# A decoder step's tail: the first expert row added by the gather, the last two row stores issued by SyncE

## The chip, the core and the metric

The kernel runs on one core of a Trainium2 chip. The metric is the time of one execution on the device in microseconds (us); lower is better. Engines: PE (TensorE), DVE (VectorE), ACT (ScalarE), POOL (GpSimd) and SP (SyncE); SP and POOL issue the DMA transfers of this kernel, each on a queue of its own, and 16 DMA engines carry them.

## The reference, cut to what matters

One layer of a hybrid decoder for 1024 prompt tokens and 32 sample tokens of width 1024, all in float32. Attention gives `x`; then each token goes to two of 16 SwiGLU experts, and the weighted sum is added to its residual row and normalised:

```python
x = x + g_a * (mix @ w_out)
h2 = modulate(rms_norm(x, norm2_g), sh_m, sc_m)
x = x + g_m * hmoe(h2, ...)      # two experts per token, weighted
y = rms_norm(x, final_norm_g)
```

So at the end each token needs `x + (row of its first expert) + (row of its second expert)`, a norm over 1024 elements, and a store.

## The kernel before

The (token, expert) pairs are sorted by expert into blocks of 64 slots; two blocks make a step of 128 slots, and there are `STEPS` = 24 steps. A step `j` gathers its tokens (`gather_x`, POOL), turns them (PE), multiplies gate and up (`gate_up`), down (`down`), and DVE weighs the result into `y_rows[:, j % 2, :]` (`keep_y`, lines 2675 and 2677, for the prompt times `g_m` as well). POOL stores these 128 rows of 4 KB into the DRAM tensor `y_of_slot` (`store_rows`, line 911; 512 KB a step). Row 0 of `y_of_slot` is zero, and slot `s` is row `1 + s`.

The tail adds the rows back to the tokens. There are nine token tiles: 0 to 7 of 128 prompt tokens each, and 8 (`NT`) with the 32 sample tokens. `x1[:, i, :]` in SBUF holds the residual rows of tile `i`. For each tile, `gather_rows(i)` (POOL, line 917) issues two indirect gathers, one for the first expert's rows into `y_a[i]` and one for the second's into `y_b[i]`, by the row numbers in `slot_i`. Both count on the semaphore `s_yp[i]`, which is full at 32. `y_a` and `y_b` lie where the expert weights were. The tiles go in `TAIL_ORDER` = 0, 1, 2, 3, 8, 4, 5, 6, 7.

To start early, tiles 0 and 1 (`TAIL_EARLY`) gather only from steps 0 to 21, and tiles 2 and 3 (`TAIL_MIDDLE`) from steps 0 to 22; a pair that lies in a later step points at row 0, and its row is added by PE straight from `y_rows` with a matrix of ones and zeros (`token_hot`, `add_last_rows`, line 1609). The other tiles gather after row tile 23 has landed. POOL's program in the tail is written out by hand: gathers of tiles 0 and 1; store of row tile 22; wait until that has landed; gathers of tile 2; store of row tile 23; gathers of tile 3; wait until row tile 23 has landed; ten gathers for tiles 8, 4, 5, 6, 7.

The sums are split over two engines. Tiles 3, 4, 6 and 7 (`TAIL_PE`) are summed by PE in PSUM (`add_on_pe`, line 1604: a block of 128 x 1024 times the identity, two matmuls that run as four instructions): first `x1`, then, once both gathers have landed, `y_a` and `y_b`. Tiles 0, 1, 2, 5 and 8 are summed by DVE (`add_rows`, lines 2712 to 2722). Then for each tile in order ACT squares and sums (line 2100) and takes the root (line 2102), DVE takes the reciprocal and scales (lines 2728 and 2730), and SP stores the tile (line 770). The gathers of a queue are served in order; SP's output stores wait for `s_y_ready`.

Of the kernel before, what the change touches and what calls it, by code (L numbers as in the profile page):

```python
# [12 lines left out]
ALU = mybir.AluOpType  # L13
# [3 lines left out]
P = 128  # L17
# [6 lines left out]
NT = SEQ // P  # L24
TILES = NT + 1
# [17 lines left out]
STEPS = BLOCKS // 2  # L43
# [15 lines left out]
def rows(i):  # L59

    return P if i < NT else NS


def cols(i):

    return slice(i * P, i * P + rows(i))
# [3 lines left out]
TAIL_ORDER = (0, 1, 2, 3, NT, 4, 5, 6, 7)  # L70
TAIL_PE = (3, 4, 6, 7)
TAIL_EARLY, TAIL_MIDDLE = (0, 1), (2, 3)


def held_from(i):

    return P * (STEPS - 2 if i in TAIL_EARLY else STEPS - 1 if i in TAIL_MIDDLE else STEPS)
# [85 lines left out]
def hybrid_decoder_step(nc, place, a, a_out):  # L163
# [9 lines left out]
    y_of_slot = nc.dram_tensor("y_of_slot", (SLOTS + 1, D), F32, kind="Internal").ap()  # L173

    with ExitStack() as ctx:
# [3 lines left out]
        def sem(name):  # L179
            return ctx.enter_context(nc.semaphore(name))  # L180

        def sems(name, n):
            return [sem(f"{name}{i}") for i in range(n)]


        n_const = sum(w for _, w in place.values())
        const = sb("const", [P, n_const])

# [24 lines left out]
        def at(offset, *shape, r=P):  # L213
            n = int(np.prod(shape))
            assert offset + n <= END
            v = mem[0:r, offset:offset + n]
            if len(shape) == 1:
                return v
            names = "abcd"[:len(shape)]
            return v.rearrange(f"p ({' '.join(names)}) -> p {' '.join(names)}",  # L220
                               **{names[i]: shape[i] for i in range(1, len(shape))})
# [69 lines left out]
        s_x = sems("s_x_loaded", 3)  # L291
# [68 lines left out]
        x1 = at(X1, TILES, D)  # L360
# [63 lines left out]
        y_rows = at(G + 1536, 2, D)  # L424
        row_homes = [n * W_SLOT + k * D for n in range(4) for k in range(W_DOWN // D)] + [n * W_SLOT + W_DOWN + k * D for n in range(2) for k in range(2)]
        y_a = {i: at(row_homes[2 * p], D) for p, i in enumerate(TAIL_ORDER)}
        y_b = {i: at(row_homes[2 * p + 1], D) for p, i in enumerate(TAIL_ORDER)}
# [69 lines left out]
        s_y_rows = sem("s_y_rows")  # L497
# [46 lines left out]
        s_ys = sems("s_y_stored", 2)  # L544
# [4 lines left out]
        s_xs = sems("s_x_slots", 2)  # L549
        s_yp = sems("s_y_of_tile", TILES)  # L550
# [63 lines left out]
        def _(sp):  # L614
# [133 lines left out]
            def fetch_down(j):  # L748
                e, is_new = {}, {}
                for half in range(2):  # L750
                    e[half] = sp.value_load(expert_i[0:1, half, j:j + 1], min_val=0, max_val=NE - 1)
                    is_new[half] = sp.value_load(is_new_i[0:1, half, j:j + 1], min_val=0, max_val=1)
                if j >= 2:
                    sp.wait_ge(s_down, 2 * (j - 1))
                for half in e:
                    load_down(j, half, e[half], {"cond": is_new[half]})
# [5 lines left out]
            for j in range(2, STEPS):  # L762
                if j + 1 < STEPS:
                    fetch_gate_up(j + 1)
                fetch_down(j)

            for p, i in enumerate(TAIL_ORDER):
                sp.wait_ge(s_y_ready, p + 1)
                y = rows_of(a_out["y_sample"]) if i == NT else a_out["y_prompt"][0, i * P:(i + 1) * P, :]
                sp.dma_start(y, y_b[i][0:rows(i), :]).then_inc(s_yout, 16)  # L770
# [6 lines left out]
        def _(pool):  # L777
            own = Own(pool, s_own_pool)
# [130 lines left out]
            def store_rows(j):  # L909
                pool.wait_ge(s_y_rows, 2 * (j + 1))  # L910
                pool.dma_start(y_of_slot[1 + j * P:1 + (j + 1) * P, :], y_rows[:, j % 2, :]).then_inc(s_ys[j % 2], 16)

            def gather_rows(i):
                r = rows(i)
                for n, y in enumerate((y_a, y_b)):
                    at_pair = slot_i[0:r, n * TILES + i:n * TILES + i + 1]
                    pool.indirect_dma_start(y[i][0:r, :], None, y_of_slot[0:1 + held_from(i), :], bass.IndirectOffsetOnAxis(at_pair, axis=0)).then_inc(s_yp[i], 16)  # L917

            for j in range(STEPS):
# [9 lines left out]
            pool.wait_ge(s_gate_up, STEPS - 1)  # L929
            for i in TAIL_EARLY:  # L930
                gather_rows(i)
            store_rows(STEPS - 2)
            pool.wait_ge(s_gate_up, STEPS)
            pool.wait_ge(s_ys[0], 16 * (STEPS // 2))
            gather_rows(TAIL_MIDDLE[0])
            store_rows(STEPS - 1)
            gather_rows(TAIL_MIDDLE[1])
            pool.wait_ge(s_ys[1], 16 * (STEPS // 2))
            for i in TAIL_ORDER:
                if i not in TAIL_EARLY + TAIL_MIDDLE:  # L940
                    gather_rows(i)
# [7 lines left out]
        def _(pe):  # L949
            ident = K("ident")  # L950
            own = Own(pe, s_own_pe)
# [234 lines left out]
            for c in range(TILES):  # L1186
                r, at_c = rows(c), cols(c)
# [154 lines left out]
            def score_pair(u):  # L1342

                i, g, _, _ = unit_of(u)
                _, slot, second, _ = units[u]
                if u >= 2:
                    pe.wait_ge(s_row_min, u - 2 if slot == 1 and second else u)
                for s0 in range(0, P * (i + 1), 512):
                    w = min(512, P * (i + 1) - s0)
                    for n in range(2):  # L1350
                        mm = pe.matmul(psum[:, score_bank(u + n) + s0 // 512, 0:w], dq_t[kv(n), g, cols(i)], dk_t[kv(n), s0:s0 + w],  # L1351
                                       start=True, stop=True)
                        if s0 + w == P * (i + 1):
                            mm.then_inc(s_qk, 1)
# [247 lines left out]
            def add_on_pe(i, rows_to_add, first, last):  # L1602
                for c in range(2):
                    mm = pe.matmul(tail_banks(i)[:, c, :], ident, rows_to_add[:, c * 512:(c + 1) * 512], start=first, stop=last)  # L1604
                return mm

            def add_last_rows(i, q, first, last):
                for c in range(2):
                    mm = pe.matmul(tail_banks(i)[:, c, :], token_hot[i, q], y_rows[:, LAST_STEPS[q] % 2, c * 512:(c + 1) * 512],
                                   start=first, stop=last)  # L1610
                return mm
# [8 lines left out]
            for i in TAIL_EARLY:  # L1620
                add_last_rows(i, 1, False, True).then_inc(s_y_sum_pe, 1)
            add_last_rows(2, 1, True, True).then_inc(s_y_sum_pe, 1)
            for i in TAIL_PE:
                freed_by = {4: 0, 6: 1, 7: 2}
                if i in freed_by:
                    pe.wait_ge(s_y_sum, TAIL_DVE.index(freed_by[i]) + 1)
                add_on_pe(i, x1[:, i, :], True, False)
                if i in TAIL_MIDDLE:
                    add_last_rows(i, 1, False, False)
                pe.wait_ge(s_yp[i], 32)  # L1630
                add_on_pe(i, y_a[i], False, False)
                add_on_pe(i, y_b[i], False, True).then_inc(s_y_sum_pe, 1)


# [473 lines left out]
        def _(dve):  # L2108
            own = Own(dve, s_own_dve)
# [10 lines left out]
            for i in range(TILES):  # L2120
                dve.wait_ge(s_rstd, i // 3 + 1)
                x = x_in[i][0:rows(i), :]
# [31 lines left out]
            n = 0  # L2154
            for job, (i, s0, width) in enumerate(INDEX_JOBS):
                to = score[i][:, s0:s0 + width]
                for h in range(GQ):
# [3 lines left out]
                    x, w = relu_out[:, h, 0:width], iw[:, i, h:h + 1]  # L2161
# [242 lines left out]
            for c in range(TILES):  # L2404
                r = rows(c)
# [36 lines left out]
                else:  # L2442
                    dve.wait_ge(s_o, TILES)
                    for q, bank in enumerate((2, 3, 4, 7)):
                        s2 = state_in[:, 2 * q:2 * q + 2, :, :].rearrange("p b j v -> p (b j v)")
                        n = own.did(dve.tensor_tensor(s2, s2, psum[:, bank, :], ALU.add))
# [262 lines left out]
            def add_rows(i):  # L2709
                r = rows(i)  # L2710
                dve.wait_ge(s_yp[i], 32)
                x, y = x1[0:r, i, :], y_a[i][0:r, :]
                if i == NT:
                    own.wait(own.did(dve.tensor_tensor(y, y, y_b[i][0:r, :], ALU.add)))
                    own.wait(own.did(dve.tensor_tensor(y, y, gate_m[0:r, 1, :], ALU.mult)))
                else:
                    own.wait(own.did(dve.tensor_tensor(x, x, y_b[i][0:r, :], ALU.add)))
                last = dve.tensor_tensor(x, x, y, ALU.add)
                if i in TAIL_EARLY + TAIL_MIDDLE:
                    own.wait(own.did(last))  # L2720
                    dve.wait_ge(s_y_sum_pe, i + 1)
                    last = dve.tensor_tensor(by_bank(x), by_bank(x), tail_banks(i), ALU.add)
                last.then_inc(s_y_sum, 1)

            def norm_and_scale(i):
# [5 lines left out]
                                         ALU.mult, ALU.mult).then_inc(s_y_ready, 1)  # L2731

            add_rows(0)
            add_rows(1)
            norm_and_scale(0)
            add_rows(2)
            norm_and_scale(1)
            add_rows(NT)
# [33 lines left out]
```

## Time and profile before

| | |
|---|---|
| timed runs | 1114.16, 1114.83, 1116.91 us; median 1114.83 |
| the profiled execution | 1113.94 us, its span (first to last instruction) 1112.2 us |
| PE busy | 1050.9 us (94%) |
| DVE / ACT / POOL busy | 624.5 / 419.4 / 121.4 us |
| mean granted clock of PE | 0.976 of full speed (full is 2.4 GHz, the other level 1.2 GHz) |

The last matmul of the last expert step runs near 1065; the tail after it is some 45 us of the span. In the trace, times are counted from the span's start. "Share" of DMA is the mean busy share of the 16 DMA engines. A DMA's "time to landing" runs from the start of its issue until its semaphore has been counted up.

### The profile page before, as it was taken

To read this page: it belongs to the slowest core of one execution; us is meant where nothing else is said; L and a number is where in the kernel's file an instruction comes from. 1 tells how busy PE (TensorE), PEld (TensorE's weight loads), DVE (VectorE), ACT (ScalarE), POOL (GpSimd) and SP (SyncE) were. 2 spreads that over 40 slices of the span, in tenths; PEclk is the share of its full clock that TensorE was granted. 3 is DMA by queue.
4 is the path that set the end of the run, shared out by engine and by line. 5 is a ranking of instruction groups with operands and counts; after the bars stand their busy time and mean duration, and the time that the engine had idled before them with its cause. 6 is when DMAs were issued, how large, how long until landed. Compare 5 with 4: busy or idle time off the path is not lost.

```text
span 1112.2 us, 15233 instructions
## 1 busy us (share of the span) xinstructions
PE 1050.9 (94%) x4936; PEld 491.2 (44%) x4936; DVE 624.5 (56%) x1409; ACT 419.4 (38%) x956; POOL 121.4 (11%) x197
## 2 busy tenths in 40 slices
PE   4899989999999999888999999988999999999995
PEld 2564433344454544554555444444333333333332
DVE  1600799999899999849775434344142232223275
ACT  5421753640487542567887222121111111111122
POOL 0302000000000003320000000011011111111051
PEclk9999999999999999789999999989899999999999
DMA  8704517530500022537000121157579496468476
GB/s 338 258 7 100 227 38 265 180 129 0 110 5 1 1 74 84 166 109 161 1 1 24 60 79 57 57 195 303 226 259 396 180 405 240 184 246 320 153 243 262
DMA packets 72598, 170.89 MB, mean 154 GB/s; under 512 B 26591, under 2 KB 43095, under 8 KB 62153
## 3 DMA queue, kind: packets, MB, share of 16 engines
q1 hardware_dynamic: 57996, 122.84, 31.6%
q0 software_dynamic: 14528, 47.13, 12.1%
q8 instruction: 39, 0.64, 0.2%
q14 instruction: 35, 0.29, 0.1%
HBM read 237.25 MB, written 23.92 MB: 235 GB/s over the span
## 4 chain that ended last, share of the span: by engine, by line
PE 59%; DVE 4%; DMA 3%; issue 2%; ACT 1%; POOL 1%; SPq 0%; POOLq 0%; DVEq 0%; ACTq 0%
PE psum L1557 15%; PE psum L1446 10%; PE psum L1581 7%; PE psum L1073 5%; PE psum L1351 3%; PE psum L1396 3%; PE psum L1386 3%; PE psum L1053 2%; PE psum L1545 2%; DMA mem<-in_w_exp_up 1%; POOL mem L917 1%; DVE mem L2484 1%; PE psum L1604 1%; PE psum L1568 1%; DMA mem<-y_of_slot,slot_i 1%
## 5 line engine op out<-in xcount | busy, mean ns | idle before, releaser
L1557 PE MATMUL psum<-mem 128*64 128x512 f32 x768 | 172.1, 601 | 3.4 <-DMA mem<-in_w_exp_up 2.3
L1053 PE MATMUL psum<-mem 128*128 128x512 f32 (+1 forms) x384 | 147.9, 541 | 1.4 <-DVE mem L2139 0.8
L1073 PE MATMUL psum<-mem 128*128 128x512 f32 x320 | 140.7, 595 | 0.0
L1446 PE MATMUL psum<-mem 128*128 128x512 f32 x256 | 113.1, 596 | 0.6 <-issue 0.6
L2699 DVE TENSOR_TENSOR mem<-psum,mem 128x256 f32<-128x256 f32 x24 | 10.2, 424 | 164.1 <-ACT mem L2079 164.1
L1053 PEld LDWEIGHTS psum<-mem 128*128 128x128 f32 x384 | 71.8, 190 | 68.8 <-issue 58.8
L1557 PEld LDWEIGHTS psum<-mem 128*64 128x64 f32 x768 | 53.8, 138 | 103.7 <-issue 99.8
L1073 PEld LDWEIGHTS psum<-mem 128*128 128x128 f32 x320 | 60.0, 190 | 77.5 <-issue 76.2
L1581 PE MATMUL psum<-mem 128*64 128x512 f32 x384 | 87.6, 598 | 0.5 <-ACT mem L2088 0.5
L2235 DVE TENSOR_SCALAR_CACHE_REDUCE marks<-mem,top_try_low 128x384 uint16<-128x384 uint16 (+2 forms) x96 | 84.5, 942 | 0.6
L2235 DVE TENSOR_SCALAR_CACHE_REDUCE marks<-mem,top_try 128x384 bf16<-128x384 bf16 (+2 forms) x90 | 79.2, 942 | 0.5
L1446 PEld LDWEIGHTS psum<-mem 128*128 128x128 f32 x256 | 47.5, 190 | 56.9 <-issue 56.9
L2079 ACT ACTIVATE mem<-psum 128x256 f32<-128x256 f32 x24 | 9.2, 383 | 163.1 <-PE psum L1557 163.1
L2675 DVE SCALAR_TENSOR_TENSOR mem<-psum,mem 128x512 f32<-128x512 f32 x48 | 36.0, 750 | 53.1 <-PE psum L1581 50.6
L2484 DVE CUSTOM_DVE_ANT_0 mem<-psum,mem 128x1024 f32<-128x1024 f32 (+7 forms) x64 | 45.9, 754 | 26.6 <-PE psum L1351 26.4
L1944 ACT ACTIVATE mem<-mem,a_min 128x1024 f32<-128x1024 f32 (+7 forms) x64 | 49.3, 775 | 19.8 <-DVE a_min L2484 19.6
L2532 DVE TENSOR_TENSOR mem<-psum,mem 128x512 f32<-128x512 f32 (+1 forms) x18 | 12.4, 688 | 63.1 <-PE psum L1446 63.1
L1581 PEld LDWEIGHTS psum<-mem 128*64 128x64 f32 x384 | 25.5, 137 | 45.0 <-issue 41.7
L1351 PE MATMUL psum<-mem 64*128 64x512 f32 (+3 forms) x192 | 41.0, 534 | 4.6 <-DVE a_min L2484 3.1
L1386 PE MATMUL psum<-const,mem 128*128 128x128 f32 x288 | 39.6, 280 | 3.9 <-DVE mem L2493 3.9
L2163 DVE TENSOR_SCALAR mem<-mem,iw 128x512 f32<-128x512 f32 (+3 forms) x10 | 4.4, 436 | 67.1 <-ACT mem L1742 67.1
L1952 ACT ACTIVATE mem<-psum 128x512 f32<-128x512 f32 x72 | 38.9, 592 | 7.7 <-PE psum L1386 7.6
(422 smaller groups left out, 1454.8 us busy)
## 6 DMA issues: line engine op xcount, KB each, us to landing
mem<-in_w_exp_gate SPq DMA_DIRECT2D x48, 1024.0 KB
mem<-in_w_exp_up SPq DMA_DIRECT2D x48, 1024.0 KB
mem<-in_w_exp_down SPq DMA_DIRECT2D x48, 1024.0 KB
mem<-in_w_ada SPq DMA_DIRECT2D x24, 1024.0 KB, 14.9
y_of_slot<-mem POOLq DMA_DIRECT2D x24, 512.0 KB, 6.0
mem<-in_x_prompt SPq DMA_DIRECT2D x16, 512.0 KB, 5.3
mem<-in_w_in SPq DMA_DIRECT2D x3, 2048.0 KB, 7.7
h_rows<-mem POOLq DMA_DIRECT2D x8, 512.0 KB, 2.9
```

The source lines that it names most:

```text
L1053: mm = pe.matmul(bank[0:rows(i), 0:width], h_t[:, k, cols(i)], w[:, k, 0:width], start=(k == 0), stop=(k == KT - 1))
L1073: mm = pe.matmul(bank[:, 0:n_t], w[:, k, c0:c0 + P], h_t[:, k, t0:t0 + n_t], start=(k == 0), stop=(k == KT - 1))
L1351: mm = pe.matmul(psum[:, score_bank(u + n) + s0 // 512, 0:w], dq_t[kv(n), g, cols(i)], dk_t[kv(n), s0:s0 + w], start=True, stop=True)
L1386: t = pe.transpose(psum[:, 4 + m % 2, q * P:(q + 1) * P], x[:, b * P:(b + 1) * P], ident)
L1446: mm = pe.matmul(psum[0:r, 2 * (p % 2) + c, :], mix_t[:, k, cols(i)], w_out[:, k, c * 512:(c + 1) * 512], start=(k == 0), stop=(k == KT - 1))
L1557: mm = pe.matmul(psum[half_rows(half), 2 + u, :].rearrange("p (n f) -> p n f", n=2), x_slot_t[:, u, k, half_rows(half)], gate_up_w[2 * u + ...
L1581: mm = pe.matmul(psum[half_rows(half), 6 + c, :], hid_t[:, u, m, half_rows(half)], down_w[2 * u + half][:, m, c * 512:(c + 1) * 512], star ...
L1944: act.activation(x, x, ACT.Exp, scale=-1.0, bias=a_min[:, i, head:head + 1], accum_out=a_sum[:, i, head:head + 1]).then_inc(s_exp, 1)
L1952: act.activation(prob_t[m % 4], psum[:, 4 + m % 2, :], copy).then_inc(s_turn_kept, 1)
L2235: dve.tensor_scalar(marks[0:r, j % 2, 0:width].bitcast(values[j].dtype), values[j], cuts[0:r, j:j + 1], None, ALU.is_ge, ALU.add, accum_ou ...
L2484: dve.tensor_tensor_reduce(x, banks, score[i], 1.0, 3 * BIG, ALU.add, ALU.min, a_min[:, i, head:head + 1]).then_inc(s_row_min, 1)
L2675: own.wait(own.did(dve.scalar_tensor_tensor(y_rows[:, u, at_c], psum[:, 6 + c, :], weight_of[:, 0, j:j + 1], gate_m[:, 0, at_c], ALU.mult, ...
```

## The change

Four edits.

1. The stores of row tiles 22 and 23 are issued by SP, after its last weight load and ahead of its output stores. They count on `s_x[1]` and `s_x[2]`, two semaphores that earlier loads have used, so POOL's waits are for higher counts. POOL now gathers tiles 2 and 3 together after row tile 22 has landed.
2. For the prompt tiles the first gather has `x1[:, i, :]` as its destination and `compute_op=ALU.add`: the row found is added to the residual row in SBUF on the way. `y_a` is used by the sample tile alone, whose sum is first multiplied by its gate. The second gather goes to `y_b[i]` as before.
3. PE adds `x1` (which holds two of the three terms) after the gather, then `y_b`. For tile 7 the second gather counts on a semaphore of its own (`s_xs[0]`), so that PE can add `x1` once the first has landed.
4. DVE adds `y_b` to `x1` in one step instead of two for tiles 0, 1, 2 and 5.

```diff
+            for j, stored in ((STEPS - 2, s_x[1]), (STEPS - 1, s_x[2])):
+                sp.wait_ge(s_y_rows, 2 * (j + 1))
+                sp.dma_start(y_of_slot[1 + j * P:1 + (j + 1) * P, :], y_rows[:, j % 2, :]).then_inc(stored, 16)
+
             for p, i in enumerate(TAIL_ORDER):
...
                     at_pair = slot_i[0:r, n * TILES + i:n * TILES + i + 1]
+                    if (i, n) == (TAIL_ORDER[-1], 1):
+                        pool.indirect_dma_start(y[i][0:r, :], None, y_of_slot[0:1 + held_from(i), :], bass.IndirectOffsetOnAxis(at_pair, axis=0)).then_inc(s_xs[0], 16)
+                        continue
+                    if n == 0 and i != NT:
+                        pool.indirect_dma_start(x1[:, i, :], None, y_of_slot[0:1 + held_from(i), :], bass.IndirectOffsetOnAxis(at_pair, axis=0),
+                                                compute_op=ALU.add).then_inc(s_yp[i], 16)
+                        continue
...
-            store_rows(STEPS - 2)
             pool.wait_ge(s_gate_up, STEPS)
-            pool.wait_ge(s_ys[0], 16 * (STEPS // 2))
-            gather_rows(TAIL_MIDDLE[0])
-            store_rows(STEPS - 1)
-            gather_rows(TAIL_MIDDLE[1])
-            pool.wait_ge(s_ys[1], 16 * (STEPS // 2))
+            pool.wait_ge(s_x[1], 16 * (TILES // 3 + TILES // 2 + 1))
+            for i in TAIL_MIDDLE:
+                gather_rows(i)
+            pool.wait_ge(s_x[2], 16 * (TILES // 3 + 1))
...
-                add_on_pe(i, x1[:, i, :], True, False)
                 if i in TAIL_MIDDLE:
-                    add_last_rows(i, 1, False, False)
-                pe.wait_ge(s_yp[i], 32)
-                add_on_pe(i, y_a[i], False, False)
+                    add_last_rows(i, 1, True, False)
+                pe.wait_ge(s_yp[i], 32 if i != TAIL_ORDER[-1] else 16)
+                add_on_pe(i, x1[:, i, :], i not in TAIL_MIDDLE, False)
+                if i == TAIL_ORDER[-1]:
+                    pe.wait_ge(s_xs[0], 16 * (STEPS // 2 + 1))
                 add_on_pe(i, y_b[i], False, True).then_inc(s_y_sum_pe, 1)
...
                 else:
-                    own.wait(own.did(dve.tensor_tensor(x, x, y_b[i][0:r, :], ALU.add)))
+                    y = y_b[i]
                 last = dve.tensor_tensor(x, x, y, ALU.add)
```

## Rows read from the trace of the kernel before

**Rows 1.** Chain of waits in order of time, tail: start us, us, what

```profile
1063.34 4.03 DMA y_of_slot<-mem
...
1070.83 0.58 POOL y_of_slot L911
...
1074.65 2.31 issue
...
1077.18 1.31 POOL mem L917
...
1086.41 9.10 DMA mem<-y_of_slot,slot_i
...
1107.81 1.28 DVE mem L2730
```

**Rows 2.** Timeline of POOL: start, length, line, operation, count, idle before and releaser

```profile
1077.18 1.31 POOL L917 DMA_INDIRECT mem<-y_of_slot,slot_i  x1 [2.53 <-DMA y_of_slot<-mem]
...
1088.92 0.95 POOL L917 DMA_INDIRECT mem<-y_of_slot,slot_i  x1 [0.30 <-issue]
```

**Rows 3.** Timeline of DVE, end of the last two steps and first tail addition

```profile
1062.29 0.75 DVE L2677 SCALAR_TENSOR_TENSOR mem<-psum,mem 128x512 f32<-128x512 f32 x1
...
1066.86 0.75 DVE L2677 SCALAR_TENSOR_TENSOR mem<-psum,mem 128x512 f32<-128x512 f32 x1
1067.53 1.22 DVE L2717 TENSOR_TENSOR mem<-mem 128x1024 f32<-128x1024 f32 x1
```

**Rows 4.** Windows: stretch, us, PE, PEld, DVE, ACT, POOL, clock, DMA share, GB/s

```profile
1065.00:1066.00 1.00, 1.00 (x7) 0.19 (x3) 0.92 (x2) 0.00 (x0) 0.00 (x0) 1.00 0.98 401
...
1067.00:1070.00 3.00, 3.00 (x9) 1.33 (x8) 2.96 (x3) 0.00 (x0) 1.58 (x2) 1.00 0.00 0
1070.00:1073.00 3.00, 3.00 (x9) 1.33 (x8) 1.52 (x2) 0.27 (x1) 2.39 (x4) 1.00 0.84 253
...
1077.00:1079.00 2.00, 1.24 (x3) 0.19 (x1) 1.97 (x3) 0.83 (x3) 1.52 (x2) 1.00 0.80 328
...
1080.00:1082.00 2.00, 2.00 (x6) 0.95 (x5) 1.93 (x4) 0.58 (x1) 1.70 (x2) 1.00 0.64 178
1082.00:1087.00 5.00, 2.96 (x7) 0.95 (x5) 4.90 (x6) 2.83 (x7) 3.78 (x5) 1.00 0.93 329
...
1092.00:1096.00 4.00, 1.77 (x5) 0.55 (x4) 3.87 (x6) 2.48 (x6) 0.00 (x0) 1.00 1.01 410
1096.00:1099.00 3.00, 3.00 (x6) 1.32 (x5) 2.62 (x3) 0.01 (x1) 0.00 (x0) 0.64 1.02 415
1099.00:1101.00 2.00, 2.00 (x4) 0.79 (x4) 0.00 (x0) 0.01 (x1) 0.00 (x0) 0.69 0.99 401
```

**Rows 5.** Single issues with time to landing: last gather, fourth and last output store

```profile
L917 POOL DMA_INDIRECT mem<-y_of_slot,slot_i x1: 947/947/947, 1088.9 to 1088.9; - x1
DMA to landing us min/median/max: 10.6/10.6/10.6
...
L770 SPq DMA_DIRECT2D out_y_prompt<-mem x1: 333/333/333, 1089.2 to 1089.2; - x1
DMA to landing us min/median/max: 9.3/9.3/9.3
...
L770 SPq DMA_DIRECT2D out_y_prompt<-mem x1: 332/332/332, 1109.1 to 1109.1; - x1
DMA to landing us min/median/max: 2.6/2.6/2.6
```

**Rows 6.** SP: its last weight-load issues (by line), its first output stores (timeline)

```profile
L727 SPq DMA_DIRECT2D mem<-in_w_exp_down x2: 73/73/73, 1050.9 to 1051.2; - x2
...
1077.77 11.79 SPq L770 DMA_DIRECT2D out_y_prompt<-mem  x4
```

**Rows 7.** Timeline of PE, its last two runs

```profile
1087.90 5.42 PE L1604 MATMUL psum<-mem,const 128*128 128x512 f32 x12 [2.94 <-DMA mem<-y_of_slot,slot_i]
1095.55 10.55 PE L1604 MATMUL psum<-mem,const 128*128 128x512 f32 x20 [2.23 <-DMA mem<-y_of_slot,slot_i]
```

More of the change, by code:

```diff
@@ L1622, in _ @@
             add_last_rows(2, 1, True, True).then_inc(s_y_sum_pe, 1)
+            freed_by = {4: 0, 6: 1, 7: 2}
             for i in TAIL_PE:
-                freed_by = {4: 0, 6: 1, 7: 2}
                 if i in freed_by:
                     pe.wait_ge(s_y_sum, TAIL_DVE.index(freed_by[i]) + 1)
-                add_on_pe(i, x1[:, i, :], True, False)
                 if i in TAIL_MIDDLE:
-                    add_last_rows(i, 1, False, False)
-                pe.wait_ge(s_yp[i], 32)
-                add_on_pe(i, y_a[i], False, False)
+                    add_last_rows(i, 1, True, False)
[3 more added lines that the diff above has]
+                    pe.wait_ge(s_xs[0], 16 * (STEPS // 2 + 1))
                 add_on_pe(i, y_b[i], False, True).then_inc(s_y_sum_pe, 1)
```

## The prediction

> **What bounds the kernel now.** I read the chain of waits first, in order of time, from the last expert step to the end. It names one resource after another, and the change touches most of them [rows 1]. Row tile 22 of the expert outputs (128 slots of `y_of_slot`) is stored by POOL at 1063.34 and has landed 4.03 us later; only then may POOL issue the gathers of token tile 2. Between those gathers and tile 3's stands the store of row tile 23, issued by POOL at 1070.83. POOL is through at 1074.65 and stands still for 2.3 us until that store has landed; at 1077.18 it starts the last ten gathers. From there the chain is a transfer (the second gather of tile 6, issued at 1086.41, 9.10 us to landing), then a run of 20 matmul instructions on PE that takes 10.55 us [rows 7], then a fixed end: square and square root on ACT, a reciprocal and a scaling on DVE (1107.81), and the last output store.
>
> Two more views say what these waits are worth. The POOL timeline shows a gather as about 0.95 us of issue plus 0.30 us, so ten take 11.7 us from first to last start [rows 2]. The DVE timeline shows when the rows of the last two steps were ready: 1062.29 + 0.75 = 1063.04 for row tile 22 and 1066.86 + 0.75 = 1067.61 for row tile 23 [rows 3]. So the store of tile 23 left 3.2 us after its data were there, held on POOL by two gathers ahead of it. The windows then show the DMA engines: empty from 1067 to 1070, 64% busy from 1080 to 1082, and full from 1082 until 1101 [rows 4]. The second half of the tail is therefore bound by the amount of data, not by POOL: the last gather is issued at 1088.92 and lands 10.6 us later, at 1099.5 [rows 2, 5].
>
> The profiled execution took 1113.94 us with a span of 1112.2; the median of the three timed runs is 1114.83, 0.89 higher. Sums are made against 1113.94, and 0.9 is added at the end.
>
> **Part 1, the two stores go to SyncE.** SP's last work before the tail is the issue of a weight load at 1051.2, and its next is the first output store at 1077.77 [rows 6]; so the two new waits on SP delay nothing. POOL loses two waits for DVE and two issues (row tile 23's took 0.58 us) and gains no wait: it still waits for both landings, now through two other semaphores. Behind those two waits stand all later gathers. A store of this size on SP's queue takes 2.6 us to landing with the engines free and 9.3 us behind a full backlog [rows 5]. Row tile 22 can leave at 1063.1 and shares the engines with the last gathers of tile 1, which are out by 1067 (share 0.00 after it): it lands near 1066.5, 0.9 us earlier. Row tile 23 can leave at 1067.65, when the engines are empty, and lands between 1070.3 and 1073. POOL issues tile 2 and 3 from about 1067.2 in some 5.3 us without the store in between, until 1072.5, and goes on without a pause: the ten gathers start near 1072.8, not 1077.18, 4.4 us earlier.
>
> That is not 4.4 us at the end, as the engines are what is full. What can be won is their idle time: 3.0 us (1067 to 1070), 0.7 (1080 to 1082), 0.9 in two windows beside them (0.16 of 3 us, 0.20 of 2 us), 4.6 in all; of this some 2 us stay, because after 1066.5 nothing is queued until the store of row tile 23 starts near 1068.5. I take 2.5 us, with bounds of 1 (the stores start late) and 4.4 (all of the earlier issue). Without other effects the second gather of tile 6 then lands at 1093.0 and the last gather at 1097.0.
>
> **Part 2, the gather that adds.** No accumulating transfer is in the trace. Eight of the 18 gathers become one; six of them (tiles 2 to 7) lie in the stretch that counts, five ahead of tile 6's second gather. The two of tiles 0 and 1 have slack, since DVE starts on tile 0 only at 1067.53 [rows 3], and what they add to the engines falls first into the idle time from 1067 on. A 512 KB transfer takes 524,288 bytes / 410 GB/s = 1.28 us of all engines [rows 4]. An adding gather must move, besides the row from HBM in and the sum out to SBUF, the old row from SBUF in. Call its extra engine time e. The lower bound is e = 0, a plain gather, if the read of SBUF runs beside the rest. The windows speak against that: gathers alone move 401 GB/s at a share of 0.98, output stores alone 401 at 0.99, and both mixed, which read SBUF and HBM at once, 410 at 1.01 [rows 4]; opposite directions add up and do not overlap. The upper bound from rows is a second whole transfer, e = 1.28. Between them lies one more read added to one read and one write, half a transfer, e = 0.64. I take that, as the nearest row, the plain gather, already holds a read and a write in its 1.28 us, and keep both ends. Below zero is excluded, as no byte is saved on the engines. On POOL the extra is between 0 and one issue, 0.95 us each; POOL would still be done before 1092 while the engines' backlog is some 10 us deep, so this costs nothing unless the backlog is gone.
>
> The Trainium skill, "Collectives: The Full Stack", Part 3, the bandwidth ceiling, tells of transfers whose engine adds on the way: they run at half the rate (32.35 against 62.28 GB/s) because an add needs two source reads on the same ring. No run here shows it; by that rule e would be 1.28, the second rival below.
>
> With e = 0.64 tile 6's second gather lands at 1093.0 + 5 x 0.64 = 1096.2 and the last gather at 1097.0 + 6 x 0.64 = 1100.8.
>
> **Part 3, PE and DVE.** PE adds two blocks per tile instead of three. Twelve instructions take 5.42 us, 0.45 each; the run of 20 that ends the kernel would take 9.0 at that pace and took 10.55, since the granted clock was 0.64 and 0.69 in 1096 to 1101 (part at 1.2 GHz, after idle stretches before) [rows 4, 7]. Until now a tile's residual block was done ahead of the landing, so that 8 instructions stood behind it; now the residual and the second row do, again 8. For tiles 3, 4 and 6 nothing is won. For the end, 8 + 12 become 8 + 8: 16 x 0.45 = 7.2 us, and 8.8 if the same 1.6 us of slow clock recurs. PE then ends at 1096.2 + 7.2 to 8.8 = 1103.4 to 1105.0; the last gather's own limit, 1100.8 + 4 x 0.45 = 1102.6, is earlier. Now it is 1106.1. DVE loses one addition of 1.22 us for each of tiles 0, 1, 2 and 5; that brings the first output stores forward by some 1 to 2 us and nothing at the end, as DVE is not on the chain there. The end from PE to the last landing stays as it is.
>
> The sum is -2.7 to -1.1 us, middle -1.9: 1112.0 on the profiled execution, 1112.9 on the median. About 0.3% (3.3 us) is what a measurement of this kernel can tell from no change, so this is "no change".
>
> **Rivals.** *The add is free* (e = 0). Tile 6's gather lands at 1093.0, PE ends at 1100.2 to 1101.8: -5.9 to -4.3, a median of 1108.9 to 1110.5. For it: the adding read is of SBUF, and nothing in the trace shows an engine reading twice for one write. Against it: the mixed window.
>
> *The add costs a second transfer* (e = 1.28). Five of them move tile 6's gather to 1099.4, or 1100.2 with what tiles 0 and 1 spill over; PE ends at 1106.6 to 1109.0: +0.5 to +2.9, a median of 1115.3 to 1117.7. This is what the mixed window favours and still mostly "no change".
>
> *Slower: the old row must have arrived before its sum is written, and the packets do not overlap* (e = 2.56, three transfers' time). The last gather lands at 1097.0 + 15.4 = 1112.4 and PE ends 1.8 us later at the earliest: +8 to +11, 1123 to 1126. It decides above e = 1.5, where five gathers cost more than the 4.3 us that the free case brings and 3.3 us on top.
>
> *Slower by the clock*: with a third of its work gone, PE idles longer between tiles, and its last 16 instructions all run at 1.2 GHz: 14.4 us from 1096.2, 1110.6, +4.5, a median of 1119.3. For it: the 0.64 after a 2.2 us idle stretch. Against: in 1082 to 1087 PE was busy 59% and kept 1.00 [rows 4].
>
> *The stores on SP do not help*: if row tile 23's store meets a backlog as the fourth output store did, the ten gathers start as late as now. Then -1.9 becomes about -0.4, still "no change".
>
> **How the numbers follow.** Forecast 0.37, free add 0.31, second transfer 0.15, dear add 0.09, clock 0.05, no help from SP 0.03. Faster by over 0.3%: 0.29 of the free add and 0.03 of the forecast. Slower: the dear add, the clock, 0.04 of the second transfer and 0.01 of the forecast, 0.19. The rest, 0.49, is within 0.3%. The range goes from below the free add (1107.5) to the clock case (1119.5) and leaves out the dear add and some mishaps.
>
> **What would show it.** The store of row tile 23 should be an SP issue near 1067.7 and POOL's pause of 2.3 us ahead of tile 8's gathers gone. The bytes that the engines move per microsecond from 1072 on, and the time to landing of the first adding gather, which finds them empty, give e. The final PE run should have 16 instructions or break into two runs of 8. I am wrong if an adding gather costs POOL far more than 2 us, if e lies outside 0 to 1.28, or if PE waits again between the last two blocks.

## The result, and the profile after

| | before | after |
|---|---|---|
| median of the timed runs | 1113.26 us (16 runs) | 1118.74 us (16 runs) |
| ratio, 95% interval | | 1.005, 1.0035 to 1.0065 |
| the profiled execution's span | 1112.2 us | 1119.8 us |

The change makes the kernel slower by 0.5%, 5.6 us, the side that had the smallest chance. The median of 1118.74 us lies inside the range given (1107.5 to 1119.5), but that is luck: the range was built on a median of 1114.83 for the kernel before, and with more runs that came out 1.6 us lower. As a difference the range ended at +4.7, and +5.6 is beyond it. In the tables below a ratio is turned into us by 1113.5, the median of before in the later runs.

The two profiled executions reach the tail at different times. The last product row of row tile 22 is ready on DVE at 1062.29 + 0.75 in the trace before [rows 3] and 1.76 us later after, so times in the tail compare less 1.76. From that point to the end of the span, "the tail" from here on, it is 49.2 us before and 55.0 after: +5.8, the whole difference of the timed runs. The tail holds the loss. One trace is one execution, though: two traces of one kernel (e1 and e9 below) have tails that differ by 3 us.

After, timeline of DVE (start, us, engine, line, operation, shapes), the row that answers to [rows 3]:

```profile
1064.05 0.75 DVE L2687 SCALAR_TENSOR_TENSOR mem<-psum,mem 128x512 f32<-128x512 f32 x1
```

After, the chain of waits in order of time (start, us, what), the answer to [rows 1]:

```profile
1064.83 7.67 DMA y_of_slot<-mem
...
1073.23 1.56 POOL mem L925
...
1091.38 12.68 DMA mem<-y_of_slot,slot_i
...
1104.19 9.61 PE psum L1613 x16
```

The new SP store of row tile 22 leaves without delay and takes 7.67 us; by POOL it took 4.03. POOL's first gather of tile 2 starts at 1071.5 on the clock of before, 3.4 us later than before and not earlier. The pause in front of tile 8 is gone, as promised, yet all that follows is late: tile 6's second gather is issued at 1091.38 and lands 12.68 us later.

After, windows (stretch, us, PE, PEld, DVE, ACT, POOL, clock, DMA share, GB/s), the answer to [rows 4]:

```profile
1062.00:1064.00 2.00, 1.65 (x8) 0.46 (x4) 1.85 (x3) 0.31 (x1) 1.69 (x2) 1.00 1.01 201
...
1066.00:1069.00 3.00, 3.00 (x13) 1.01 (x10) 2.64 (x4) 0.00 (x0) 0.00 (x0) 1.00 0.98 194
1069.00:1070.00 1.00, 1.00 (x4) 0.42 (x3) 1.00 (x2) 0.00 (x0) 0.00 (x0) 1.00 1.01 401
...
1080.00:1082.00 2.00, 0.00 (x0) 0.00 (x0) 0.66 (x1) 0.00 (x0) 1.66 (x2) 0.97 0.98 201
...
1092.00:1096.00 4.00, 3.60 (x9) 1.41 (x8) 3.27 (x6) 1.85 (x4) 3.39 (x3) 0.98 1.05 282
...
1104.00:1108.00 4.00, 3.81 (x5) 1.78 (x6) 0.00 (x0) 0.00 (x0) 0.00 (x0) 0.50 1.00 385
```

Here e can be read. Where adding gathers hold the engines alone (1062 to 1064, 1080 to 1082) the engines are full and move 201 GB/s; plain gathers moved 401 at the same share [rows 4]. An adding gather takes the engines twice as long: e = 1.28 us, the upper of the two ends. The first windows also show why the SP store was late: from 1066 to 1069, after its issue at 1064.83, the engines still work at the adding gather's rate, and only then does the rate rise to 401.

The packets by queue show the same directly (queue and kind, packets, MB, share of the engines; q0 is POOL's queue, q1 SP's). After, from the store's issue to 1068.43, then from 1068.43 to 1071:

```profile
q0 software_dynamic: 209, 0.76, 103.1%
```

```profile
q0 software_dynamic: 138, 0.50, 53.3%
q1 hardware_dynamic: 111, 0.44, 41.9%
```

For 3.6 us no packet of SP's queue was moved; then the two queues shared the engines almost evenly.

After, POOL's adding gathers as a group by line (busy us, mean ns), the answer to [rows 5]:

```profile
L925 POOL DMA_INDIRECT mem<-y_of_slot,slot_i x8 | 12.7, 1588 | 14.2 <-DMA y_of_slot<-mem 8.8 <-issue 5.4
```

The last gather, a plain one issued at 1095.33, lands 14.9 us later (10.6 before).

After, timeline of PE, its last runs, the answer to [rows 7]:

```profile
1088.69 5.39 PE L1613 MATMUL psum<-mem,const 128*128 128x512 f32 x8 [10.41 <-DMA mem<-y_of_slot,slot_i]
1094.48 3.67 PE L1613 MATMUL psum<-mem,const 128*128 128x512 f32 x8 [0.40 <-DMA mem<-y_of_slot,slot_i]
1104.19 9.59 PE L1613 MATMUL psum<-mem,const 128*128 128x512 f32 x16 [6.04 <-DMA mem<-y_of_slot,slot_i]
```

The last run has 16 instructions, as forecast, but after 6.04 us of idleness it goes at a granted clock of 0.50, that is 1.2 GHz, from 1104 to 1108, and takes 9.59 us instead of 7.2.

### The profile page after: what moved, and what is told of

The parts are those of the page before. It is cut to its first block, busy times and chain, and to the rows that moved or that the text cites. A ratio compares the mean times of both kernels' runs of the same rounds, so it can differ in the third digit from the quotient of the medians.

```text
span 1119.8 us, 15200 instructions
## 1 busy us (share of the span) xinstructions
PE 1047.0 (93%) x4920; PEld 489.6 (44%) x4920; DVE 620.3 (55%) x1405; ACT 419.1 (37%) x956; POOL 126.3 (11%) x195
## 4 chain that ended last, share of the span: by engine, by line
PE 58%; DVE 4%; DMA 3%; issue 1%; ACT 1%; POOL 1%; SPq 0%; POOLq 0%; DVEq 0%; ACTq 0%
PE psum L1566 15%; PE psum L1455 10%; PE psum L1590 7%; PE psum L1082 5%; PE psum L1360 3%; PE psum L1395 3%; PE psum L1405 3%; PE psum L1062 2%; PE psum L1554 2%; DMA mem<-in_w_exp_up 1%; DMA mem<-y_of_slot,slot_i 1%; DVE mem L2494 1%; PE psum L1613 1%; PE psum L1577 1%; PE psum L1466 1%
## 5 line engine op out<-in xcount | busy, mean ns | idle before, releaser
L2685 DVE SCALAR_TENSOR_TENSOR mem<-psum,mem 128x512 f32<-128x512 f32 x48 | 36.0, 751 | 53.1 <-PE psum L1590 50.6
L1954 ACT ACTIVATE mem<-mem,a_min 128x1024 f32<-128x1024 f32 (+7 forms) x64 | 49.3, 775 | 19.5 <-DVE a_min L2494 19.4
L906 POOL DMA_INDIRECT mem<-h_rows,ids_i x24 | 23.7, 989 | 163.1 <-PE psum L1554 150.5
```

The source lines that it names most:

```text
L1954: act.activation(x, x, ACT.Exp, scale=-1.0, bias=a_min[:, i, head:head + 1], accum_out=a_sum[:, i, head:head + 1]).then_inc(s_exp, 1)
L2685: own.wait(own.did(dve.scalar_tensor_tensor(y_rows[:, u, at_c], psum[:, 6 + c, :], weight_of[:, 0, j:j + 1], gate_m[:, 0, at_c], ALU.mult, ...
```

## The experiments

Theory A: an adding gather holds the DMA engines for a second transfer's time, and this also delays the stores behind it; the move of the stores is a gain by itself. Rivals: the stores on SP are the loss (B), PE's slow clock is (C), adding has a cost of its own beyond engine time (D), POOL's longer issue is (E).

The last column is the tail in the run's one trace (49.2 us before). In these traces row tile 22 is ready anywhere between 1059.2 and 1069.9, although the kernels do almost the same up to there, so a good part of the scatter of the times lies ahead of the tail.

| run | stores by | tiles added by the gather | ratio (95%) | us | tail, us |
|---|---|---|---|---|---|
| after | SP | 0 to 7 | 1.005 (1.0035 to 1.0065) | +5.6 | 55.0 |
| e1, and e9 again | SP | none | 0.9976 (0.996 to 0.9991), 0.9964 (0.9946 to 0.9983) | -2.7, -4.0 | 42.8, 45.8 |
| e2 | POOL | 0 to 7 | 1.0078 (1.0059 to 1.0098) | +8.7 | 55.4 |
| e3 | SP | 2 to 7 | 1.0023 (1.0006 to 1.0041) | +2.6 | 51.7 |
| e4 | SP | 0, 1 | 1.0 (0.9981 to 1.0019) | 0.0 | 49.6 |
| e5 | SP | none, 8 plain transfers more | 1.0063 (1.0039 to 1.0087) | +7.0 | 54.2 |
| e6 | SP | none, POOL held 0.55 us per tile | 0.9997 (0.998 to 1.0014) | -0.3 | 50.8 |
| e7 | SP | 0 to 7, PE's idle time filled | 1.0029 (1.0016 to 1.0043) | +3.2 | 53.1 |
| e8, and e10 again | SP | 7 | 0.9938 (0.9916 to 0.996), 0.996 (0.9942 to 0.9978) | -6.9, -4.5 | 44.4, 44.1 |
| e11 | SP | 4, 6, 7 | 0.9998 (0.9978 to 1.0017) | -0.2 | 48.3 |
| e12 | POOL | 7 | 0.9987 (0.9969 to 1.0006) | -1.4 | 48.0 |

**The stores alone.** The second expert's rows and the first's are gathered plainly, and the sums are those of before; `ADDED` lists the tiles whose first gather adds.

```diff
+ADDED = ()
...
-                    if n == 0 and i != NT:
+                    if n == 0 and i in ADDED:
```

> Both row stores on SP, all 18 gathers plain, PE and DVE add as before. Theory A (an adding gather holds the DMA engines twice as long, and row tile 22's store on SP was late only because the two adding gathers of tiles 0 and 1 filled the engines ahead of it): row tile 22's store lands within 4 us of its issue (7.7 in the changed kernel) and the time is 2 to 4 us under the kernel before. Rival B (a store on SP's queue gets little of the engines beside POOL's gathers, whatever these are): it lands after 6 us or more, and the time is 2 us or more above the kernel before. Rival C (the loss is PE's, which idles longer and runs at 1.2 GHz at the end): 0 to 2 us under before, as PE's work is that of before.

As theory A has it, twice (e9 below), with the store landing in 4.10 us here and 4.61 in e9, a little over the 4 given. The rest of the tail follows earlier (chain of waits, start, us, what):

```profile
1063.08 4.10 DMA y_of_slot<-mem
...
1082.64 8.25 DMA mem<-y_of_slot,slot_i
1090.93 8.87 PE psum L1611 x20
```

SP's second store lands in 2.6 us, and tile 6's second gather is issued at 1082.64 instead of 1086.41 and has landed at 1090.9 instead of 1095.5, with the tail beginning at the same time as in the trace before. In this execution the clock stayed at 1.00 through PE's last run (8.87 us for 20). It was the fastest of its twelve runs; in e9's trace, the slowest of its twelve, tile 6's second gather took 11.24 us to land instead of 8.25. Here a packet of SP's queue is moved within the first 2 us (1063.08 to 1065.08):

```profile
q1 hardware_dynamic: 27, 0.11, 13.5%
```

B falls. C, with 0 to 2 us under before, is not excluded by the interval of e1 alone.

**The adding gathers alone**, stores by POOL as before (the diff is the change without its first hunk and with the old order of POOL's tail).

> The adding gathers with PE's and DVE's shorter sums, both row stores on POOL as before. Theory A: the engines need 8 x 1.28 us more and all the stores and gathers share one queue, so 6 to 9 us above the kernel before, at least as slow as the changed kernel (+5.5). Rival B: the stores on SP were the loss, so this is no slower than before (-2 to +1). Rival C: about as the changed kernel, +4 to +6.

+8.7, the slowest of all. By the times the change was a gain of about 3 us and a loss of about 9 in one. That the stores on SP gain as much beside adding gathers as beside plain ones is not shown: the intervals of e2 and of the change overlap, and their tails, 55.4 and 55.0 us, are level.

**Which tiles.** `ADDED` is 2 to 7 in one run and 0, 1 in the other.

> The changed kernel, but tiles 0 and 1 gather plainly and are summed by DVE in two steps as before. Theory A: row tile 22's store lands within 4 us again, POOL goes on 3 to 4 us earlier than in the changed kernel, and the end comes 2 to 4 us earlier: +1.5 to +3.5 against the kernel before. Rival B: no earlier landing, the time of the changed kernel (+5.5). Rival C: the last PE run still starts after a long idle stretch at half clock; within 1 us of the changed kernel.

> The changed kernel, but tiles 2 to 7 gather plainly; only tiles 0 and 1 add in the gather. Theory A: row tile 22's store is late by 3 to 4 us as in the changed kernel, but the engines have nothing extra after 1075: +0 to +2 against the kernel before. Rival B: +2 or more. Rival C: 0 to 2 us under the kernel before.

The two parts add up. With the mean of e1 and e9, -3.3, as the level of the stores alone, tiles 2 to 7 cost 5.9, tiles 0 and 1 cost 3.3, together 9.2; the changed kernel lies 8.9 above that level. Each of these figures has an interval of 2 to 3 us to either side. The chains show the store of row tile 22 back at 4.57 us where tiles 0 and 1 are plain (first line, e3), and at 7.59 where only they add (second, e4):

```profile
1060.55 4.57 DMA y_of_slot<-mem
```

```profile
1059.85 7.59 DMA y_of_slot<-mem
```

So two adding gathers that nobody waits for still cost some 3 us, by what they hold up. In e4 the delay reaches the end through PE: tile 3's second gather lands late, PE has been idle for 6.27 us, and from there it runs without a pause to the end, the first of it at a granted clock of 0.50 to 0.55 (1080 to 1087):

```profile
1081.29 22.09 PE psum L1611 x44
```

At the pace of e1's last run (8.87 us for 20) these 44 would take 19.5 us, so 2.6 us of it is the slow clock.

**The cost, with other transfers.** The kernel of e1 with a plain store of 512 KB ahead of each prompt tile's first gather, into rows that nobody reads any more (POOL also waits, ahead of its first gather, until these rows have been read for the last time, and at its end for the stores):

```diff
+                if i != NT:
+                    pool.dma_start(h2_dram[i * P:(i + 1) * P, :], final_g).then_inc(s_h2d[0], 16)
                 for n, y in enumerate((y_a, y_b)):
```

> Both row stores on SP and all 18 gathers plain, as in the run with the stores alone; ahead of each prompt tile's first gather POOL also issues a plain store of 512 KB into a DRAM tensor that nobody reads any more (this work is added, the outputs are the reference's). No transfer adds. Theory A (an adding gather is slow only because it holds the engines for a second transfer's time, 1.28 us): the loss of the changed kernel comes back with plain transfers, 7 to 10 us above the run with the stores alone, 4 to 7 above the kernel before. Rival D (adding is slow for a reason of its own, the read, add and write of one row in sequence): a plain transfer on the same queue costs less, 0 to 5 us above the stores alone.

+7.0 against before and some 10.3 above the stores alone, at the upper end of what theory A gave and just past it. Eight plain transfers do to the kernel what eight adding gathers do, and row tile 22's store lands late behind them too, 8.07 us after its issue. The windows of this run show the same full engines, now at the plain rate (clock, share and GB/s are the last three columns):

```profile
1092.00:1096.00 4.00, 4.00 (x10) 1.71 (x9) 3.18 (x5) 2.25 (x4) 3.39 (x4) 0.98 1.03 419
```

In the changed kernel the same share from 1092 to 1096 moved 282 GB/s. The plain transfers move more bytes in the time; adding counts the row once and holds the engines for two. D isn't needed. Issuing such a store takes POOL 0.57 us, near what an adding gather's issue costs it more, so this run alone does not part A from E; the next one does. The two kernels are not alike in PE's sums (20 instructions at the end here, 16 there), so an extra of 1 or 2 us for adding itself is not excluded.

**POOL's issue.** The kernel of e1, with POOL clearing a dead buffer:

```diff
+                if i != NT:
+                    own.wait(own.did(pool.memset(x_slot[:, 0, 0:512], 0.0)))
```

> Both row stores on SP, all gathers plain; ahead of each prompt tile's first gather POOL clears a dead buffer of 128x512, about 0.55 us, which is what an adding gather's issue costs POOL more (1.55 against 0.98 us). Rival E: POOL's longer issue is the loss; then 4 to 7 us above the run with the stores alone. Theory A: the engines' backlog hides POOL, 0 to 1.5 us above it.

Neither: 2.3 us above e1 (3.7 above e9). The windows tell why (from 1070 to 1075 the share is 0.82):

```profile
1075.00:1080.00 5.00, 3.25 (x8) 1.58 (x9) 4.90 (x6) 1.44 (x3) 4.15 (x5) 1.00 0.86 297
```

With plain gathers POOL has no room: it issues one per 1.25 us and the engines need 1.28, so 0.55 us more per tile leaves the engines at 0.82 to 0.86. In the changed kernel the engines are at 0.94 to 1.06 from 1077 to 1104; there the longer issue is covered. Ahead of that it may have a part: in e6 row tile 22's store lands 5.13 us after its issue, 0.5 to 1.0 later than in e9 and e1. So E is a cost in its own right, but at most a small part of the one that was paid.

**The clock.** The changed kernel with matmuls on constants in PE's idle time, 8 ahead of tile 3's wait and 5 ahead of tile 6's:

```diff
+                if i in FILL:
+                    after = TAIL_PE[TAIL_PE.index(i) + 1]
+                    pe.wait_ge(s_y_sum, TAIL_DVE.index(freed_by[after]) + 1)
+                    for _ in range(FILL[i]):
+                        pe.matmul(tail_banks(after)[:, 0, :], ident, const[:, 0:512], start=True, stop=True)
```

> The changed kernel, with PE's idle time filled: 8 matmuls of 128x128 by 128x512 on constants ahead of tile 3's wait and 5 ahead of tile 6's, into the PSUM banks that the next tile clears (added work, no result changes). Rival C: the last run of 16 matmul instructions, 9.6 us at a granted clock that fell to 0.5, takes 7.2 at full clock; the time falls by 2 to 3 us against the changed kernel, +2.5 to +3.5 against the kernel before. Theory A: the clock is a part of the loss only, as the last gather lands 14.9 us after its issue; the same 2 us at most, and the kernel stays at least 2 us above the kernel before.

2.4 us under the changed kernel by the times (the intervals of the two ratios overlap a little), 1.9 by the tails, and +3.2 against before. PE's end in this run:

```profile
1102.14 4.46 PE L1646 MATMUL psum<-const 128*128 128x512 f32 x10
1108.08 5.69 PE L1615 MATMUL psum<-mem,const 128*128 128x512 f32 x12 [1.49 <-DMA mem<-y_of_slot,slot_i]
1114.23 1.98 PE L1615 MATMUL psum<-mem,const 128*128 128x512 f32 x4 [0.45 <-DMA mem<-y_of_slot,slot_i]
```

At full clock (1.00 in all windows from 1102 to 1119) PE overtakes the transfers and waits 0.45 us for tile 7's last gather. The slow clock is thus some 2 of the 5.6 us, and what is left behind it is the DMA engines' time. C explains a part and is itself a result of the longer wait for the gathers.

**One adding gather.** `ADDED = (7,)`, stores on SP; then three tiles, and tile 7 with the stores by POOL, with the stores alone repeated beside them.

> Both row stores on SP; only tile 7's first gather adds, as in the changed kernel with its second gather on a semaphore of its own. Theory A: one adding gather moves the last landing by 1.3 us, but with the stores on SP the end is PE's run of 20 instructions, 8.9 us, which becomes 16; the two about cancel or win: 0 to 2 us under the run with the stores alone, 3 to 5 under the kernel before. Rival D: an adding gather at the very end costs its whole latency, 1 to 3 us above the run with the stores alone.

> The run with both row stores on SP and nothing else, repeated beside the next three on one chip. 2 to 4 us under the kernel before by theory A, as measured once (ratio 0.9976).

> Stores on SP and tile 7 alone added by its gather, repeated. Theory A (16 instead of 20 instructions at the end against 1.28 us more of the engines): 0 to 2 us under the stores alone on the same chip. If its lead of some 4 us (ratio 0.9938 against 0.9976, in different jobs) is real, it is 3 us or more.

> Stores on SP, the first gathers of tiles 4, 6 and 7 add. Theory A: three adding gathers in the full stretch, 3 x 1.28 = 3.8 us more of the engines than the stores alone and 2.6 more than tile 7 alone, of which the shorter PE sums give back nothing for tiles 4 and 6: 1 to 3 us above the run with tile 7 alone. If adding were harmless in the second half of the tail, it would be level with it.

> Row stores on POOL as before, tile 7 alone added by its gather. Theory A: the end before was PE's run of 20 (10.55 us behind tile 6's landing), 16 now, and the last landing 1.3 us later has room: 1 to 3 us under the kernel before. If the gain of tile 7 needs the stores on SP, no change against before.

e8 came out faster than the 3 to 5 us under before that were expected, but its lead over e1 of some 4 us, which came from separate measurements, was not there when the two kernels were measured side by side (e9, e10): 0.9964 against 0.996, level. Three adding gathers (e11) cost 4.2 us against one (e10), more than the 1 to 3 forecast; in e11's trace PE's last 16 instructions, after 4.05 us of idleness, took 8.80 us instead of some 7. With stores by POOL, tile 7's gain of 1.4 us is in the range, but its interval holds 1. The kernels with the stores on SP and at most one adding gather beat the kernel before by 3 to 7 us and the changed kernel by 8 to 12. The stores on SP are the part that is shown; whether tile 7 adds to it stays open.

## Why the prediction was wrong

The forecast was "no change", -1.9 us; it came out at +5.6.

- **The step that failed is Part 2, e.** I took 0.64 us, half a transfer, on the ground that the plain gather already holds a read and a write; both ends had been named, and the runs show the upper one, 1.28 (201 against 401 GB/s at full engines; e5 by other means). With five such gathers ahead of tile 6's second one that is 3.2 us. The mixed window [rows 4] leaned that way: a read from SBUF and a read from HBM, of different transfers, did not overlap. I named that as evidence against e = 0 and then took a middle without a row of its own. The Trainium skill ("Collectives: The Full Stack", Part 3, the bandwidth ceiling) gives the same factor for the adding transfers of a collective: they read two sources on one ring and run at half the rate. The trace agrees, at 201 against 401.
- **Second in Part 2: "the two of tiles 0 and 1 have slack".** Their readers have slack, but the queue behind them has not. The store of row tile 22 landed 7.67 us after its issue, not near 3.4, and with it POOL went on 3.4 us later than before. That is some 3.3 us by e4, of which even the second rival, which had the right e and ended at +0.5 to +2.9, had only 0.8.
- **What bounds** the second half of the tail was read rightly: the amount that the engines move sets the end, and PE comes behind it. The first half was not: there the landing of row tile 22's store set the pace, and in the changed kernel the engines were 18% busy from 1072 to 1075.
- **Part 3.** 16 instructions instead of 20 is right. The slow clock was allowed for with 0 to 1.6 us and took 2.4 (9.59 against 7.2); e7 gets about that back. Its rival was priced for all 16 instructions at 1.2 GHz and had the place right. With +4.5 it also came nearest in time, but with e = 0.64 and the late store left out, so that nearness is luck.
- **Part 1 held, where the gathers are plain.** The forecast was 2.5 us of engine time, bounds 1 to 4.4; the stores alone measured -2.7 and -4.0. In e1 row tile 23's store landed at 1070.2 (1070.3 to 1073 forecast), and tile 8's first gather started at 1073.64, 3.5 us earlier than before (1072.8 forecast). One term of it missed: row tile 22's store was to land 0.9 us earlier and took 4.10 to 4.61 us, no less than by POOL (4.03).
- **POOL's longer issue** was put at nothing while the backlog lasts, and that holds for the second half of the changed kernel's tail; e6 shows what it costs where the backlog is thin.

The sum with the runs' values: -3.3 for the stores, 5.9 for tiles 2 to 7 (the clock and the shorter sum within it), 3.3 for tiles 0 and 1: +5.9, measured +5.6. From the forecast to the result, as an estimate: -1.9, and 3.2 for e, 3.3 for tiles 0 and 1, 1.6 for the clock (2.4 against 0.8 in the middle of the sum), -0.8 for the stores: +5.4. The terms overlap, as e4's 3.3 holds slow clock of its own, so it is partly luck that this sum closes so well. None of the three signs of being wrong that the prediction named came true: e stood at its upper end, and the store behind the adding gathers was not among them.

## What to carry to other kernels

Before a sum is moved into a transfer, ask whether the DMA engines or the compute engines are full at that place: here the addition taken from PE and DVE was cheap there and cost a whole transfer on the engines that were the bound. A transfer that nobody waits for is not free when a short one that somebody waits for comes behind it. And a change with two parts wants two runs: one part, worth 3 us by itself, hid inside a loss.

## What the runs showed of the hardware that I had not expected

An adding gather of 512 KB moves at 201 GB/s with the engines full, half the plain rate, and its issue takes POOL 1.59 us instead of 0.95 to 1.0. A store on SP's queue, issued 1.3 us after POOL's last gather of tile 1 (1063.50), did not share the engines from the start with the gathers ahead of it, although the two use different queues: none of its packets was moved for 3.6 us, and only from then on did the queues share the engines (53.3% and 41.9%). That is not peculiar to adding: in e5, 1.2 us after the last of the plain gathers and with two plain stores among them, it had no packet for 2.9 us either; in e1, 2.9 us after the last of four plain gathers, it had packets within 2 us. Why it waits is not shown.
